# Second block of a two-block transformer layer on one core: attention, output projection and norms interleaved tile by tile, with other matmuls placed between them

## The edit

- The second block's projections are reordered: gate v, u, q, spatial mixing, k, then v of tiles 0 and 1. The gate's layer norm, gating and sum of squares run on VectorE during the projections; v of tiles 2 and 3 is projected in the first two steps of the attention loop. The transposes of q and k come after these.
- Attention goes from tile 3 to tile 0, in one loop of 28 steps. A finished tile's attention norm, output projection (in two parts, gate chunks and attention chunks, summed in one PSUM bank per half), post norm, residual add and feed-forward norm are done in later steps of the same loop, at fixed steps by tile.
- The feed-forward's first two weight items are used early: tokens of tiles 1 to 3 (384 columns) inside the loop, tile 0 (128 columns) after it.
- Square root on ScalarE and reciprocal on VectorE are replaced by three Newton steps for 1/sqrt on VectorE for most norms of the second block (all tiles at once for the gate's two norms, single tiles for the others; the last tile of each of the others keeps the square root).

```diff
-        g_pm, g_pm_src = row_place("g_post_mix_row", "g_post_mix", "g_post_mix", 61440)
+        ln_rows, ln_rows_src = row_place("ln_rows", "ln_gain", "ln_bias", 69632)
+        g_pm, g_pm_src = row_place("g_post_mix_row", "g_post_mix", "g_post_mix", 32768)
         g_pf, g_pf_src = row_place("g_post_ffn_row", "g_post_ffn", "g_post_ffn", 73728)
...
         units = [(blk, g, four) for blk in range(TILES) for g in range(KV_HEADS) for four in range(2)]
-        units2 = [(tile, c) for tile in range(TILES) for c in range(4)]
+
+        BACKWARD = list(reversed(range(TILES)))
+        units2 = [(tile, c) for tile in BACKWARD for c in range(4)]
+
+        NORMED, TURNED, PROJECTED, COPIED, ADDED, SCALED, HALVED = (
+            [4 * r + s for r in range(TILES)] for s in (7, 8, 9, 10, 12, 14, 15))
+        STEPS2 = HALVED[-1] + 1
+
+        V_STEPS, GATE_STEPS = (0, 0, 0, 1), (4, 5, 6, 7)
...
+            def iterates(self, tile):
+
+                return self.iterated and tile != self.order[-1]
+
+            def buffer(self, tile):
+                return self.normed[self.order.index(tile) % 2]
+
+            def freed_by(self, tile):
+                n = self.order.index(tile)
+                if n >= 2:
+                    return "turned", self.tag, self.order[n - 2], self.width // 512 - 1
+                if self.follows:
+                    return "turned", self.follows.tag, self.follows.order[TILES - 2 + n], self.follows.width // 512 - 1
+
+            def stats(self, kind, tile):
+                c = self.stat + 4 * ("squares", "variance", "inverse").index(kind) + tile
+                return stats[:, c:c + 1]
...
         gate_norm = Norm("gate", lambda n: u_gate[:, n, :], W2, EPS2, "g_out", 4, lambda n: ("gated", 7),
-                         usual_buffers, after=(("attended2",), ("xt_low", "pre", TILES - 1, 1)),
-                         dst_after=(("projected",),))
-        attn_norm = Norm("attn", lambda n: o2[:, n, :], W2, EPS2, "g_out", 0, lambda n: ("o2", 4 * n + 3),
-                         usual_buffers, after=(("attended2",),), dst_after=(("projected",),))
-        post_norm = Norm("post", lambda n: y2[:, n, :], D, EPS2, None, 0, lambda n: ("y2_made", n, 1), usual_buffers,
-                         on_scalar=True)
-        ff_norm = Norm("ff", lambda n: resid[:, n, :], D, EPS2, "g_pre_ffn", 0, lambda n: ("mixed2", n), usual_buffers)
+                         usual_buffers, dst_after=(("projected",),), order=BACKWARD, stat=16)
+        attn_norm = Norm("attn", lambda n: o2[:, n, :], W2, EPS2, "g_out", 0,
+                         lambda n: ("o2", 4 * BACKWARD.index(n) + 3), attn_buffers, dst_after=(("projected",),),
+                         order=BACKWARD, stat=28, iterated=True)
+        post_norm = Norm("post", lambda n: y2[BACKWARD.index(n) % 2], D, EPS2, None, 0, lambda n: ("y2_made", n, 1),
...
+            def token_major_all(job, made):
+                token_major(job, xt, 2, by_tile_ready(pre_norm), lambda tile: (made, *job[1:], tile))
+
+            token_major_all(("v_gate",), "v_gate_made")
+            token_major_all(("u_gate",), "u_made")
+            token_major_all(("qk", 0), "qk_made")
+            for g in range(8):
+                bank = claim("all", ("spatial", g), ("gated", g))
+                pe.wait_ge(*at("v_normed", TILES - 1))
+                pe.wait_ge(*at("causal"))
+                T.matmul(bank[:, 0:256], w_sp[:, g, :], v_gate[:, :, g * DH:(g + 1) * DH], start=True,
+                         stop=True).then_inc(*up("banks_filled", "spatial", g))
+            mark("banks_filled", "gates_mixed")
+            token_major_all(("qk", 1), "qk_made")
+            v_held = [take() for _ in range(2)]
+
+            def project_values(tile):
+                bank = claim("fill", ("v2", tile), ("v2_made", tile))
+                pe.wait_ge(*at(*pre_norm.done(tile)))
+                for kk, (n, w) in enumerate(v_held):
+                    wait_item(n)
+                    done = products(bank, kk, [4, 4], xt, tile, w, 2)
+                    if tile == TILES - 1 and kk == 0:
+                        done.then_inc(*up("items_used", "item_used", n))
+                done.then_inc(*up("banks_filled", "v2", tile))
+                if tile == TILES - 1:
+                    mark("banks_filled", "item_used", n)
+                    mark("banks_filled", "projected")
+
+            project_values(0)
+            project_values(1)
             for which in range(2):
                 for tile in range(TILES):
...
             mark("banks_filled", "qk_all_turned")
-            token_major(("u_gate",), xt, 2, by_tile_ready(pre_norm), lambda tile: ("u_made", tile))
-            token_major(("v_gate",), xt, 2, by_tile_ready(pre_norm), lambda tile: ("v_gate_made", tile))
-            mark("banks_filled", "projected")
...
-            def mix(g):
-                bank = claim("attn", ("spatial", g), ("gated", g))
-                pe.wait_ge(*at("v_normed", TILES - 1))
-                pe.wait_ge(*at("causal"))
-                T.matmul(bank[:, 0:256], w_sp[:, g, :], v_gate[:, :, g * DH:(g + 1) * DH], start=True,
-                         stop=True).then_inc(*up("banks_filled", "spatial", g))
-
-            for s in range(len(units2) + 3):
+
+            held = [take() for _ in range(4)]
+            y2_banks = [None, None]
+
+            def project_gating(tile):
+                for half in range(2):
+                    n, w = held[half]
+                    wait_item(n)
+                    y2_banks[half] = claim("fill", ("y2", half, tile), ("y2_made", tile, half))
+                    pe.wait_ge(*at(*gate_norm.done(tile)))
+                    for c in range(4):
+                        done = mm3(y2_banks[half], [of_tile(h, 4 + c, tile) for h in xt],
+                                   [h[:, c * 512:(c + 1) * 512] for h in w], c == 0, False)
+                    if tile == BACKWARD[-1]:
+                        done.then_inc(*up("items_used", "item_used", n))
+
+            def project_attention(tile):
+                for half in range(2):
+                    n, w = held[2 + half]
+                    wait_item(n)
+                    pe.wait_ge(*at(*attn_norm.done(tile)))
+                    for c in range(4):
+                        done = mm3(y2_banks[half], [of_tile(h, c, tile) for h in xt],
+                                   [h[:, c * 512:(c + 1) * 512] for h in w], False, c == 3)
+                    done.then_inc(*up("banks_filled", "y2", half, tile))
+                    if tile == BACKWARD[-1]:
+                        mark("banks_filled", "item_used", n)
+
+
+            ff_held, ff_banks = [], []
+
+            def feed_forward_first(last):
+                columns_ = slice(0, P) if last else slice(P, SEQ)
+                if not last:
+                    ff_held.extend(take() for _ in range(2))
+                    for kind in ("silu", "up"):
+                        for c in range(2):
+                            ff_banks.append(claim("attn", (kind + "_product", 0, c), (kind, 0, c)))
+                pe.wait_ge(*at(*ff_norm.done(BACKWARD[-1 if last else -2])))
+                for m, bank in enumerate(ff_banks):
+                    n, w = ff_held[m // 2]
+                    wait_item(n)
+                    e = m % 2
+                    for k in range(CHUNKS):
+                        done = mm3(bank[:, columns_], [h[:, k * 256 + e * P:k * 256 + (e + 1) * P] for h in w],
+                                   [h[:, k, 0:1, :] if last else h[:, k, 1:TILES, :] for h in xt], k == 0, k == CHUNKS - 1)
+                    if last:
+                        done.then_inc(*up("banks_filled", ("silu", "up")[m // 2] + "_product", 0, e))
+                        if e == 1:
+                            mark("banks_filled", "item_used", n)
+
+            for s in range(STEPS2):
                 if s < len(units2):
                     scores2(s)
+                if 0 <= s - 3 < len(units2):
+                    values2(s - 3)
                 if 0 <= s - 2 < len(units2):
                     turn_probabilities2(s - 2)
-                if s >= 3:
-                    values2(s - 3)
-                if 9 <= s < 13:
-                    mix(2 * (s - 9))
-                    mix(2 * (s - 9) + 1)
-            mark("banks_filled", "attended2")
-
-            for step in turns(4, 2 * TILES, 1):
-                for k, n in step:
-                    if k == 2:
-                        turn_norm(*pair_norms[n])
-            mark("banks_filled", "all_turned")
-
-            token_major(("y2", 0), xt, 2, lambda c, tile: attn_norm.done(tile), lambda tile: ("y2_made", tile, 0))
-
-            def turn_post(step):
-                for k, tile in step:
-                    if k == 4:
-                        turn_norm(ff_norm, tile)
-
-            token_major_by_tile(("y2", 1), xt, 2, lambda c, tile: attn_norm.done(tile), lambda tile: ("y2_made", tile, 1),
```

(248 more changed lines are left out.)

150 lines of the change are left out of this document (48 added, 102 removed).

## What the kernel has to compute

```python
def second_block(x, positions, ...):
    h = rms_norm(x, pre_mix_norm)
    q, k, v_a, u, v_s = jnp.split(h @ w_in, [512, 1024, 1536, 2048], axis=-1)
    q, k = partial_rotary(q, positions), partial_rotary(k, positions)   # 8 heads of 64
    attn = dilated_mixture_attention(q, k, v_a)     # causal, three dilated windows, softmax over all three
    u = gelu(u); v = layer_norm(gelu(v_s))          # width 512
    sgu = u * (causal(w_spatial) mixed over the tokens of each chunk of 128, on v, + b_spatial)
    mixed = concatenate([rms_norm(attn, attn_out_norm), rms_norm(sgu, sgu_out_norm)], axis=-1)
    x = x + rms_norm(mixed @ w_out, post_mix_norm)
    h = rms_norm(x, pre_ffn_norm)
    f = (silu(h @ w_gate) * (h @ w_up)) @ w_down    # d_ff = 2816
    return x + rms_norm(f, post_ffn_norm)
```

## Where the time went without the edit

| what | value |
|---|---|
| time, median of 3 runs | 2387.57 us (2384.95 to 2392.82) |
| the profiled execution: its time / its span | 2382.03 us / 2380.1 us |
| TensorE (PE) busy in the span | 2238.6 us, 94% |
| VectorE (DVE) busy | 1500.4 us, 63% |
| ScalarE (ACT) busy | 985.6 us, 41% |
| GpSimd (POOL) busy | 607.7 us, 26% |
| granted TensorE clock, mean | 0.968 |

### Its profile

How to read it: one execution, slowest core, us unless ns; L and a number is a source line. 1 busy time by engine, 2 the same in 40 slices (tenths; PEclk the granted TensorE clock), 3 DMA queues, 4 the chain that set the end, 5 groups by cost and what they waited for, 6 DMA issues and landing times.

```text
span 2380.1 us, 27222 instructions
## 1 busy us (share of the span) xinstructions
PE 2238.6 (94%) x11009; PEld 1920.3 (81%) x11009; DVE 1500.4 (63%) x2323; ACT 985.6 (41%) x1434; POOL 607.7 (26%) x337
## 2 busy tenths in 40 slices
PE   6999998999899999999999999999899777999998
PEld 4756887889899998998889888888678556888887
DVE  3575335799998998747767677878742635332233
ACT  3453333333349999732333323323333434222322
POOL 1000002335454444514524343444100012000000
PEclk9999999999899999999999999999999768999999
DMA  3101333226357999978978888999422101323222
GB/s 148 54 18 60 105 112 112 87 89 203 125 174 290 350 356 335 360 275 296 347 283 308 316 296 334 368 350 358 169 80 89 36 25 64 106 89 103 92 99 78
DMA packets 127549, 448.63 MB, mean 188 GB/s; under 512 B 9408, under 2 KB 58688, under 8 KB 98752
## 3 DMA queue, kind: packets, MB, share of 16 engines
q1 hardware_dynamic: 31536, 225.46, 26.6%
q0 software_dynamic: 36864, 134.23, 15.5%
q10 hardware_dynamic: 59024, 87.20, 10.2%
HBM read 403.86 MB, written 42.99 MB: 188 GB/s over the span
## 4 chain that ended last, share of the span: by engine, by line
PE 67%; DVE 18%; ACT 7%; DMA 5%; issue 2%; POOL 0%; ACTq 0%; DVEq 0%
PE bank L432 21%; PE bank L433 20%; PE bank L434 20%; ACT hot_w L1163 2%; ACT staged L1178 2%; DVE low L1438 2%; ACT high L924 2%; DVE hot L1787 1%; DMA raw<-in_v_experts 1%; DMA row_squared<-in_u_experts,row_i 1%; DMA row_normed<-in_u_experts,row_i 1%; PE bank L842 1%; DVE top_i L1650 1%; PE bank L584 1%; DVE key_score L1652 1%
## 5 line engine op out<-in xcount | busy, mean ns | idle before, releaser
L1438 DVE TENSOR_TENSOR low<-raw,high 128x2048 fp32r<-128x2048 f32 x183 | 419.6, 2297 | 531.8 <-ACT high L924 530.4
L432 PE MATMUL bank<-xt_high,high 128*128 128x384 f32 (+1 forms) x1736 | 638.6, 368 | 19.6 <-POOL xt_low L2129 10.3
L433 PE MATMUL bank<-xt_low,high 128*128 128x384 f32 (+1 forms) x1736 | 624.6, 360 | 0.0
L434 PE MATMUL bank<-xt_high,low 128*128 128x384 f32 (+1 forms) x1736 | 624.3, 360 | 0.0
L924 ACT ACTIVATE high<-raw 128x2048 fp32r<-128x2048 f32 x211 | 402.7, 1912 | 297.7 <-DMA raw<-in_weights 144.1
L432 PEld LDWEIGHTS bank<-xt_high,high 128*128 128x128 f32 x1736 | 329.6, 190 | 60.9 <-issue 26.4
L434 PEld LDWEIGHTS bank<-xt_high,low 128*128 128x128 f32 x1736 | 329.3, 190 | 28.5
L433 PEld LDWEIGHTS bank<-xt_low,high 128*128 128x128 f32 x1736 | 330.0, 190 | 27.2 <-issue 0.2
L432 PE MATMUL bank<-high,weight_high 128*128 128x512 f32 x768 | 299.2, 390 | 1.7 <-DVE weight_low L1828 1.7
L433 PE MATMUL bank<-low,weight_high 128*128 128x512 f32 x768 | 299.0, 389 | 0.0
L434 PE MATMUL bank<-high,weight_low 128*128 128x512 f32 x768 | 299.0, 389 | 0.0
(11 more groups left out here) (256 smaller groups left out, 3191.1 us busy)
## 6 DMA issues: line engine op xcount, KB each, us to landing
raw<-in_weights SPq DMA_DIRECT2D x83, 1024.0 KB, 4.8
raw<-in_u_tiles SPq DMA_DIRECT2D x64, 1024.0 KB, 6.7
raw<-in_v_experts SPq DMA_DIRECT2D x64, 1024.0 KB, 7.7
expert_gates<-staged ACTq DMA_DIRECT2D x12, 2048.0 KB, 11.4
gate_in<-expert_gates ACTq DMA_DIRECT2D x32, 768.0 KB, 10.7
spilled_hidden<-hidden ACTq DMA_DIRECT2D x20, 768.0 KB, 8.2
hidden<-spilled_hidden ACTq DMA_DIRECT2D x20, 768.0 KB, 9.3
resid<-in_x SPq DMA_DIRECT2D x4, 512.0 KB, 6.6
```

The lines of the kernel that those rows point to most:

```text
L432: T.matmul(o, l[0], r[0], start=first, stop=False)
L433: T.matmul(o, l[0], r[1], start=False, stop=False)
L434: return T.matmul(o, l[1], r[0], start=False, stop=last)
L1438: V.tensor_tensor(low_items[n % RING][:, :], raw_items[n % RING][:, :], high_items[n % RING][:, :].bitcast(F32), ALU.subtract).then_inc(*u ...
```

## A guess before measuring

TensorE was taken to bound the whole kernel, but not where the change acts. Of at most 71 us, about 5, 16, 8 and 8 were given back, leaving about 34: 2388 - 34 = 2353 us, range 2336 to 2374.

## Measured

The kernel needs nearly the same time, 0.48% less.

| | median | lowest to highest |
|---|---|---|
| before, 6 runs | 2389.1 us | 2384.95 to 2392.82 |
| after, 6 runs | 2378.0 us | 2370.26 to 2379.39 |

The ratio is 0.9952, 95% interval 0.9939 to 0.9965: the change makes the kernel 0.5%, about 11 us, faster, where 34 us were forecast. The profiled execution took 2378.36 us, its span is 2376.6 us.

The account below looks back on a forecast made before the run.

Parts of the forecast that it names:

- What there was to win, 71 us: First attention score to feed-forward: 44 us without a matmul plus about 27 us of missing clock, at most 71 us.
- Opening, 5 us given back: Start of attention: about 5 us of the 71 lost, since q and k are turned right before the first scores.
- Loop, 16 us given back: Steps in which the units' own latency or a clock at half still shows: 16 us of the 71 lost.
- 8 us given back for the last tile's chain: Projection, post norm and feed-forward norm of the last tile, only partly covered by early feed-forward matmuls: 8 us lost.
- 8 us for issuing 96 matmuls again for 128 columns: First feed-forward items: 96 matmuls issued a second time for 128 columns, 8 us of the 71 lost.
- VectorE not the bound in sum: Four stretches: of VectorE's 92 us about 18 leave, Newton chains add about 13; stays under TensorE's roughly 125 us.
- The way to be slower, a clock at the lower level through most of the loop: Shorter gaps still keep the clock low, some 110 us of matmul work take twice their time: about 2395 us; slower 0.04.

## Review

### Why the prediction was right in its direction and wrong in its size

The direction was right, and the traces bear out the mechanism of the gain: attention and the norms left TensorE idle and at a lower clock, and with other matmuls placed between them it is busy for 102.08 of 118.2 us at 0.93. No run takes single matmuls out of the loop to price them. The forecast was 34 us, 2353 us in all; the medians show 11 us, 2378 us, outside the range given. **The main cause of the outcome is a gain in the loop, of which the tail gives half or more back: TensorE reaches the last tile's transposes 15.3 us after the tile is ready, because they stand behind the 384-column matmuls that were to fill the wait; the 3.57 us gap that follows puts the clock at 0.50, and it stays there through the 96 matmuls of 128 columns, which take 20.5 us.** With those eight transposes put between the second and third of the four wide accumulations, nothing else changed, the narrow matmuls took 10.7 us at a clock of 1.00 and the kernel 2367.9 us, ratio 0.9904 (0.9880 to 0.9929). With the first pair of items neither split nor used as filling it took 2361.7 us, ratio 0.9886 (0.9870 to 0.9903): 28 us faster than before by the medians and 23.5 by the stage, where the changed kernel has 11 and 11.7.

Point by point:

- **What there was to win, 71 us: held.** It was 44 us without a matmul and an estimated 27 us of lower clock. Subtracting from it what the changed kernel still loses gives 71 - 1.2 (opening) - 23 (loop) - 34.4 (tail and narrow matmuls) = 12.4 us, against 11.7 us by the stage.
- **Opening, 5 us given back: too high.** The first scores waited 1.2 us for the transposed k, no more.
- **Loop, 16 us given back: too low by 7.** The idle time alone was 118.2 - 102.08 = 16.1 us; the clock of 0.93 over 102 us is 7 us more. One gap of 5.5 us, where VectorE makes the low parts of two weight items one after the other, stands out, but it is not a saving that lies ready: with the two items split in different steps of the loop the idle time fell to 13.5 us, the clock of the loop to 0.86, and the kernel took 2382.1 us, ratio 0.9974 (0.9964 to 0.9983).
- **The tail: 8 us given back for the last tile's chain, which the early feed-forward matmuls cover in part, and 8 us for issuing 96 matmuls again for 128 columns. This is the step that failed.** Together they are 34.4 us where 16 were given back: 11.1 us idle and 1.8 us of clock up to the first feed-forward matmul (20.2 us, busy 9.06, clock 0.80), 2.9 us of clock in the wide part (20.4 us at 0.86), 3.5 us in the second gap, and 15.1 us because the narrow matmuls took 20.5 us where the same columns, a quarter of the 21.8 us of a full pair (96 x 0.227), would take 5.4. The forecast took the wide part as cover for the last tile's chain and did not read TensorE's program as an order: work that fills a wait also holds up what stands behind it. The tile was scaled at 1989.47 us, four microseconds into a filling of 19.4. It also had no term for the lower clock in the tail: at full clock the narrow matmuls take 10.7 us, 5.3 us more than 5.4, and the 8 us for the second issue would have been enough.
- **The filling by itself was not at fault, nor the split.** With the split kept and both parts behind the last tile's transposes, the wide part ahead of the narrow one, the kernel took 2364.9 us, ratio 0.9910 (0.9889 to 0.9930), and the narrow part ran at 1.00; the pair took 5.6 us longer than unsplit (29.0 against 23.4 us). The three kernels without the late transposes and the gap (2361.7, 2364.9 and 2367.9 us; stages of 278.7, 280.5 and 276.0 us) have overlapping intervals, so whether the filling, well placed, is worth anything is not settled.
- **VectorE not the bound in sum: held.** It had 71.6 of 118.2 us in the loop. With square roots instead of nine Newton chains it had 10.5 us less there and the kernel took 2379.1 us, ratio 0.9957 (0.9943 to 0.9971), the same as with them. ScalarE had 14.6 us more to do in exchange, so this shows that the Newton steps did not take the gain, but not what they cost by themselves.
- **The way to be slower, a clock at the lower level through most of the loop, did not happen:** the loop ran at 0.93, from 0.70 and 0.50 before. But a gap and the lower clock behind it are what made the narrow matmuls slow, after the loop.

That the granted clock moves between two levels, 1.2 and 2.4 GHz, by what TensorE did just before is also what the Trainium skill says in "TensorE: Matmul & The Clock Gate", section "What's actually happening". By that page the lower level is the default state, and activity releases it. The trace agrees as to the gap: 0.50 behind the 3.57 us, 1.00 without it. But 20.5 us of narrow matmuls with no idle time behind that gap did not bring the full clock back, and the measurement decides.

What stays open is what brings the clock back. Behind gaps of 3.25 and 4.62 us it was at 1.00 again after about 3.1 us of 512-column and 5.7 us of 384-column matmuls, but not within 20.5 us of 128-column ones. In the loop it took 3.7 us of matmuls behind the gap of 5.5 us, and 12 us behind one of 3.5 us when the two weight items were split in different steps. No run here separates the kinds of matmuls behind the gaps. The 18.5 us of idle time that the unsplit kernel still has in its tail (waits of 4.1, 2.5, 8.7 and 3.3 us) were not worked on.

### What to carry to other kernels

Before placing work into a wait of an engine that works through its program in order, as TensorE's matmuls did here, compare its length with the wait and look at what stands behind it: place the next link of the critical chain inside the filling, at the point where its input is ready (here 4 us into 19.4 us). Price a gap by the clock of what follows it as well, above all where many narrow matmuls follow: 3.6 us of idle time cost another 10 us here. And don't count a saved wait as saved time before the clock is read: with 2.6 us less idle time this loop was 5.4 us longer.

### What the runs showed of the hardware that was not expected

- **A pair of weight load and 128-column matmul took 0.111 us at the full clock and 0.214 us at half** (96 in 10.7 and in 20.5 us), and the weight loads were busy all of the time in both, as these two stretches show, first the changed kernel, then the kernel with the transposes placed earlier:

```profile
2009.50:2029.50 20.00, 20.00 (x94) 20.00 (x95) 6.86 (x5) 6.71 (x6) 0.00 (x0) 0.50 0.24 79
```

```profile
2010.00:2020.50 10.50, 10.50 (x97) 10.50 (x96) 3.67 (x3) 3.93 (x5) 0.00 (x0) 1.00 0.28 100
```

  So a quarter of the columns costs half of the time (0.111 against 0.227 us), and the lower clock doubles the pair. The Trainium skill, "TensorE: Matmul & The Clock Gate", section "LDWEIGHTS (loading the stationary operand)", gives a load's time as its columns divided by 1.2 in ns, 107 ns for 128. At full clock the pair's 111 ns is close to that; at half clock its 214 ns is twice as much, and the measurement decides.
- **Tiny VectorE operations grew fivefold and more beside a GpSimd operation.** In one Newton chain two operations on 128x1 took 1.09 and 1.18 us, where the next ones of the same two lines took 0.22 and 0.16 us:

```profile
1939.59 1.09 DVE L1554 SCALAR_TENSOR_TENSOR newton<-newton 128x1 f32<-128x1 f32 x1
1940.71 1.18 DVE L1562 SCALAR_TENSOR_TENSOR newton<-newton 128x1 f32<-128x1 f32 x1
1941.93 0.22 DVE L1554 SCALAR_TENSOR_TENSOR newton<-newton 128x1 f32<-128x1 f32 x1
1942.19 0.16 DVE L1562 SCALAR_TENSOR_TENSOR newton<-newton 128x1 f32<-128x1 f32 x1
```

```profile
1939.40 2.48 POOL L2250 TENSOR_TENSOR xt_low<-xt_gained,xt_high 128x512 fp32r<-128x512 f32 x2 [15.17 <-ACT xt_high L1054]
```

  (The second fence is GpSimd's timeline at the same time.) The Trainium skill, "SBUF — State Buffer", section "Who interferes with whom", says that a VectorE instruction with two SBUF inputs contends with a GpSimd instruction that reads SBUF. The trace agrees in the overlap, with 1.09 and 1.18 us beside 0.22 and 0.16; no run here moved the GpSimd work away to test it.
